# Latent attention: the softmax quotient made in eight pieces between the row maxima, the reciprocal kept in PSUM

**Profiler page.** One profiled execution on the slowest core, in us unless ns is written; L12 is line 12 of the kernel. 1 busy time (PEld: TensorE's weight loads), 2 busy tenths in 40 slices (PEclk: granted clock), 3 DMA queues, 4 the chain that ended last, 5 costly groups with the idle time before them and its releaser, 6 DMA issues. The chain is left out here.

```text
span 4144.9 us, 51199 instructions
## 1 busy us (share of the span) xinstructions
PE 3791.2 (91%) x19002; PEld 2624.7 (63%) x19002; DVE 2231.5 (54%) x3655; ACT 1659.1 (40%) x2882; POOL 2494.2 (60%) x1393
## 2 busy tenths in 40 slices
PE   8999999999989999689989999999999899996898
PEld 8788774545546566457787887755555455664577
DVE  3012135555569999575530121356554799995754
ACT  3112114333358888561031121133333588884610
POOL 1221327877769999654512213177777699996555
PEclk9999999999999999899999999999999899998999
DMA  5333534233320220435353335312333201205353
GB/s 175 127 137 114 167 118 98 55 84 70 88 55 2 54 55 6 102 108 185 128 179 124 135 117 168 119 39 55 72 69 72 55 15 42 56 6 108 105 183 131
DMA packets 182238, 391.37 MB, mean 94 GB/s; under 512 B 18110, under 2 KB 99240, under 8 KB 171112
## 3 DMA queue, kind: packets, MB, share of 16 engines
q1 hardware_dynamic: 181128, 386.70, 33.2%
q10 hardware_dynamic: 864, 1.41, 0.2%
HBM read 254.88 MB, written 135.67 MB: 94 GB/s over the span
## 5 line engine op out<-in xcount | busy, mean ns | idle before, releaser
L1270 POOL TENSOR_TENSOR mla_sum_pool<-mla_sum_pool,mla_probs 128x1024 f32<-128x1024 f32 (+1 forms) x336 | 783.3, 2331 | 232.4 <-ACT mla_probs L1231 207.8
L1288 DVE TENSOR_REDUCE carry_row_max<-psum 128x1 f32<-128x512 f32 x688 | 473.3, 691 | 448.2 <-PE psum L1103 442.8
L1231 ACT ACTIVATE mla_probs<-psum 128x1024 f32<-128x1024 f32 x384 | 373.3, 1021 | 721.9 <-PE psum L1140 717.3
L1513 ACT ACTIVATE diff_probs<-psum,diff_shift 128x1024 f32<-128x1024 f32 x512 | 566.6, 1112 | 194.8 <-DVE diff_shift L1584 189.0
L1577 DVE TENSOR_REDUCE diff_row_max<-psum 128x1 f32<-128x1024 f32 x512 | 612.8, 1218 | 53.2 <-PE psum L1448 38.3
L1460 PE MATMUL psum<-ident,diff_probs 128*128 128x128 f32 x2048 | 329.9, 284 | 107.0 <-DVE diff_turned L1611 73.5
L615 PE MATMUL psum<-in_x_hi,in_w_hi 128*128 128x512 f32 x1024 | 405.1, 396 | 2.7 <-ACT in_mla_val L724 2.7
L615 PE MATMUL psum<-carry_firsts,in_w_hi 128*128 128x512 f32 x1024 | 405.9, 396 | 0.0
L615 PE MATMUL psum<-in_x_hi,in_w_lo 128*128 128x512 f32 x1024 | 402.4, 393 | 0.0
L1460 PEld LDWEIGHTS psum<-ident,diff_probs 128*128 128x128 f32 x2048 | 215.7, 141 | 285.5 <-issue 190.5
L1153 PE MATMUL psum<-mla_probs,mla_v_op 128*64 128x512 f32 x1536 | 373.2, 607 | 0.0
(11 more groups left out here) (206 smaller groups left out, 7389.0 us busy)
## 6 DMA issues: line engine op xcount, KB each, us to landing
in_w_raw<-in_w_in SPq DMA_DIRECT2D x64, 512.0 KB, 3.9
split_d<-in_out SPq DMA_DIRECT2D x64, 512.0 KB, 2.6
raw_d<-in_out SPq DMA_DIRECT2D x32, 512.0 KB, 2.6
mq_d<-in_out SPq DMA_DIRECT2D x48, 256.0 KB, 3.4
mk_d<-in_out SPq DMA_DIRECT2D x48, 256.0 KB, 4.0
carry_firsts<-split_d SPq DMA_DIRECT2D x48, 256.0 KB, 7.9
carry_weights<-split_d SPq DMA_DIRECT2D x48, 256.0 KB, 7.6
early_queries<-split_d SPq DMA_DIRECT2D x16, 768.0 KB, 19.8
```

What stands on the lines that cost most here:

```text
L1231: nc.scalar.activation(probs[:, s % RING, :].rearrange("p (a n) -> p a n", n=CH), psum[:, S0 + 2 * (s % 2):S0 + 2 * (s % 2) + 2, :], ACT.E ...
L1270: nc.gpsimd.tensor_tensor(acc, start, probs[:, s % RING, mine], ALU.add).then_inc(pool_added, 1)
L1288: nc.vector.tensor_reduce(row_max[:, u % 2, qb, n:n + 1], psum[:, sweep_bank(g), :], AX.X, ALU.max).then_inc(maxed, 1)
L1513: nc.scalar.activation(dst[:, half * HALF:(half + 1) * HALF].rearrange("p (a n) -> p a n", n=CH), banks(n, m, half), ACT.Exp, bias=shift[: ...
```

**Old kernel.**

| what | value |
|---|---|
| median of three runs | 4144.4 us |
| the profiled execution: its time, its span | 4146.74 us, 4144.9 us |
| busy share of the span: PE, POOL, DVE, ACT | 91%, 60%, 54%, 40% |
| latent attention, first and last sweep product (layers 1 and 2 together) | 612 us to 3196 us |
| `maximum` (L1288), 128x1 <- PSUM 128x512, mean | 691 ns, 688 times |
| subtraction L926, 128x1024 out of PSUM and SBUF, mean | 1221 ns |
| `divide` multiply (L1305) min, median, max | 692, 1851, 1873 ns |
| first maximum after the quotient in the unit looked at | starts 1026.24 us |
| first store of that quotient issued | 1026.35 us |
| a pair of steps in the same unit: starts of its first score product | 1006.87, 1012.40 us |
| first sweep product that reads the head just loaded, in that unit | 1038.13 us |
| time in which the sweep products waited for that head's leads (`k_a<-kr_d`), all units | 1.3 us, 3 times |

**Reference program.**

```python
def block(args):
    qn, qr = args
    sc = (jnp.einsum('bqhd,bkhd->bhqk', qn, k_nope)
          + jnp.einsum('bqhr,bkr->bhqk', qr, k_rope))
    p = jax.nn.softmax(sc.astype(jnp.float32) * scale, axis=-1)
    return jnp.einsum('bhqk,bkhd->bqhd', p.astype(v.dtype), v)
```

**Change tried.**

`divide` is cut into 8 pieces of 64 columns. Each piece writes its reciprocal back into the AUX bank in PSUM and multiplies from there into `o_out`. One piece follows each of the eight maxima of steps 6 to 9 of the next unit; where no sweep is left (the last two quotients of a layer) the eight come together at step 6. The other engines' waits on `inverted` become waits on `o_ready`, which now counts eight for a quotient.

```diff
@@ sync: store
-                    sp.wait_ge(o_ready, u + 1)
+                    sp.wait_ge(o_ready, PIECES * (u + 1))
@@ tensor: turn_max, total
-                        pe.wait_ge(inverted, u - 1)
+                        pe.wait_ge(o_ready, PIECES * (u - 1))
...
-                        pe.wait_ge(inverted, u)
+                        pe.wait_ge(o_ready, PIECES * u)
@@ scalar: raw_out
-                        act.wait_ge(o_ready, u - 1)
+                        act.wait_ge(o_ready, PIECES * (u - 1))
@@ vector
-                def divide(u):
-                    dve.wait_ge(z_psum, u + 1)
-                    dve.wait_ge(pv_copied, u + 1)
-                    if u >= 2:
-                        dve.wait_ge(o_stored[u % 2], 32 * (u // 2))
-                    nc.vector.reciprocal(o_out[:, u % 2, :], psum[:, AUX, :]).then_inc(inverted, 1)
-                    dve.wait_ge(inverted, u + 1)
-                    nc.vector.tensor_tensor(o_out[:, u % 2, :], o_raw[:, u % 2, :], o_out[:, u % 2, :], ALU.mult
+                def divide(u, piece):
+                    at = slice(piece * CH // PIECES, (piece + 1) * CH // PIECES)
+                    if piece == 0:
+                        dve.wait_ge(z_psum, u + 1)
+                        dve.wait_ge(pv_copied, u + 1)
+                        if u >= 2:
+                            dve.wait_ge(o_stored[u % 2], 32 * (u // 2))
+                    nc.vector.reciprocal(psum[:, AUX, at], psum[:, AUX, at]).then_inc(inverted, 1)
+                    dve.wait_ge(inverted, PIECES * u + piece + 1)
+                    nc.vector.tensor_tensor(o_out[:, u % 2, at], o_raw[:, u % 2, at], psum[:, AUX, at], ALU.mult
                                             ).then_inc(o_ready, 1)
...
                             maximum(2 * (s + NB + LEAD) + g)
+                            if Z_AT < kb <= Z_AT + PIECES // 2 and u >= 1:
+                                divide(u - 1, 2 * (kb - Z_AT - 1) + g)
+                    elif kb == Z_AT + 1:
+                        for n in range(PIECES):
+                            divide(u - 1, n)
...
-                    if kb == Z_AT + 1 and u >= 1:
-                        divide(u - 1)
```

More of the change, by code:

```diff
@@ L967, in latent_attention @@
     DRAIN = Z_AT + 1
-    LAST = UNITS - 1
+    LAST, PIECES = UNITS - 1, 8
     carry, carry_sems = carry
```

**Effect.** The edit cost 1.1% of the run time.

The kernel with the change takes 4190.0 us (median of four runs, 4185.0 to 4197.0) against 4143.1 us before: ratio 1.0109, 95% interval 1.0094 to 1.0124, about 47 us slower. The profiled execution took 4186.7 us, its span is 4184.9 us.

What follows compares the result with a forecast made beforehand. PE was taken to set the pace in latent attention, 5.5 us a pair of steps without a stall. 4144 - 20 + 52 + 4 gave about 4180 us, lowered to 4177 us for somewhat quicker pieces; range 4155 to 4196.

Steps and rivals of the forecast that it cites:

- the whole quotient stalls PE some 2.2 us a unit: Latent attention: the quotient occupies DVE, sweep banks fill, its pair of steps takes 7.75 us against 5.5; some 20 stalls, 44 us.
- pieces between the maxima take off about half of it: Latent attention: with pieces the stall is 1.2 us a unit instead of 2.2, saving 20 us in 20 units.
- priced a piece at 0.8 us: On DVE: a piece takes 0.8 us, a maximum with its piece 1.5 us, four 6 us against the pair's 5.5.
- the last two quotients of each layer: At each layer's end: the lumps of pieces cost some 4 us more.
- the loads come late: Loads of the head after next, behind the store: no slack; the last lead lands near 1043.5, wanted at 1037.
- The stall was put at 6.5 us: PE at the sweep awaiting the late lead: 6.5 us for four heads in each of two layers, 52 us.
- The step that failed: PE's waits for late loads: priced at 6.5 us each, 52 us in all, with no clock cost named.
- The way to the other side: Pieces of 0.4 us or less gain near 40 us, late loads cost 36; about 4135 us; faster by over 0.2%: 0.08.

**Why the prediction was right, and where it was short.**

The change makes the kernel about 47 us slower (4190.0 against 4143.1 us) because the loads of the head after next stand in program order behind the store of the softmax quotient, that store now waits for the last of eight pieces, and those loads had no slack. PE waited 8 times for them, 45 us, and worked at half its clock behind the waits, some 24 us more. Two runs show the cause from both sides. With the change kept and only the loads issued ahead of the store, the kernel took 4121.4 us. With the kernel before, its quotient whole, and only the loads held back, it took 4196.7 us, against 4146.8 us for the kernel before timed beside it.

Point by point:

- That the whole quotient stalls PE some 2.2 us a unit, 44 us in all, and that pieces between the maxima take off about half of it: right. The pair of steps with the quotient was 2.2 us too long before, the two pairs with pieces are 1.0 us too long together. The prediction priced a piece at 0.8 us. Its two instructions do last 0.56 + 0.22 us, but the next maximum starts before the multiply has ended, so that a piece holds DVE for 0.64 us only (a maximum with its piece 1.33 us, a maximum alone 0.69). Units without a load fell from 47.4 to 46.2 us, 1.2 us against the 1.0 forecast, so 24 us instead of 20.
- That the last two quotients of each layer, made of eight pieces in a row, cost some 4 us: right in size, 2 x 1.9 us, but it is the last one alone. There PE waits for it, and eight pieces take 5.9 us where the whole took 4.1. The one before it costs nothing: a layer's last unit takes 34.6 us before and after.
- That the loads come late, and that the sweep products (PE's products for the row maxima) pay for it in four heads of each layer: right. The stall was put at 6.5 us and measured 5.6, because the pieces were quicker and the last one ended 0.8 us sooner: 45 us for 52.
- The step that failed: the wait was priced as idle time alone, 52 us. In the trace, PE comes out of such a wait at a granted clock of 0.50 and stays there, for 9 us in the stall looked at. With 20 useless products filling most of each of the same waits the clock stayed at 1.00 in the stall looked at, and the kernel took 4168.0 us instead of 4190.0, although the loads were as late. The clock was worth 3.0 us a wait (units of 54.9 against 51.9 us), 24 us. The late loads thus cost 69 us, not 52.
- The way to the other side, a time of 4135 us, needed pieces of 0.4 us or less; they take 0.64. Its sum was also off: 4144 - 40 + 36 is 4140 us, without anything for the layers' ends.

Put together: 4143 - 24 + 45 + 24 + 4 = 4192 us, for 4190.0 measured. The forecast sum of 4180 us (4177 as the point) was 10 us short of the measured time: the missing clock (24 us) was partly covered by too long a stall (7 us) and too small a saving (4 us). The direction and the path were foreseen; that the number came so close is in part luck.

The forecast took the change as one thing. Its halves work apart: with the reciprocal in PSUM but in one piece the kernel took 4113.4 us, 33 us less than the 4146.8 us of the kernel before beside it. The multiply out of PSUM takes 687 ns where it took 1851 with both inputs in SBUF, which more than halves PE's stall (1.95 to 0.77 us) and releases the store 1.1 us earlier. The cut into pieces added nothing to that in units without a load (46.2 against 46.3 us) and, by making the store and the loads behind it later, brought the whole loss. The order of the issues was not tried on the kernel before, nor together with the undivided quotient in PSUM.

**What to carry to other kernels.**

When work is spread out to shorten a stall, its last part ends later: look for everything that stands behind its end in program order on other queues, and compare the landing of those transfers with their first use; here the two were 0.3 us apart in the unit looked at before the change. Look for transfers that do not depend on a store and are issued behind it: with the loads put ahead of the store the changed kernel was 69 us quicker. A wait of PE can cost more than its length (here 8.7 us for 5.6), so price what the granted clock shows behind comparable waits as well.

**What the runs showed of the hardware.**

- The granted clock was 0.50 behind PE waits of 5.7 and of 3.5 us (9 us long behind the former), and the cost of the fall was 3.0 us each behind the former (54.9 against 51.9 us a unit, by filling the wait). It also dipped around a wait of 1.94 us (0.89 over 15 us with the loads held back, 0.91 over 20 us in one unit of the kernel before) and stayed at 1.00 around another of the same length; going by their lengths, a few units did so in the kernel before and most with the loads held back. What decides between them these runs do not show.
- The multiply of 128x512 numbers takes 1851 ns (median) with both inputs in SBUF while POOL adds, 692 ns at the end of a layer, after POOL's last addition, and 686 to 689 ns at all times with one input in PSUM. The Trainium skill, page "SBUF — State Buffer", section "Who interferes with whom", says that a DVE instruction with two SBUF inputs contends with a GpSimd instruction that reads SBUF and one with at most a single SBUF input, outside what it calls the two-port modes, does not; the trace agrees.
- A reciprocal from PSUM to PSUM of 64 columns takes 556 ns and one of 512 columns 3356 ns: (3356 - 556) / 448 = 6.25 ns a column and some 0.16 us for each instruction. Eight pieces are 4.45 us. Into SBUF the 512 columns take 3347 ns.
